# Attention-branch and output weights loaded by casting DMAs, and the gate's factor 0.5 moved to the post norm, in a transformer block on 8 cores

**Trace summary.** How to read it: one execution, slowest core, us unless ns; L and a number is a source line. 1 busy time by engine, 2 the same in 40 slices (tenths; PEclk the granted TensorE clock), 3 DMA queues, 4 the chain that set the end, 5 groups by cost and what they waited for, 6 DMA issues and landing times.

```text
span 2125.2 us, 44446 instructions; the slowest of 8 cores (2118.9 to 2125.2 us)
## 1 busy us (share of the span) xinstructions
PE 1975.7 (93%) x13505; PEld 1141.3 (54%) x13505; DVE 1005.7 (47%) x2552; ACT 838.2 (39%) x1906; POOL 888.7 (42%) x1278
## 2 busy tenths in 40 slices
PE   2787858999999999999999999999999999999998
PEld 1444535666666666666666544444444444444443
DVE  3777766776777767767774221212121222222121
ACT  3677644555555555555554221213122222212111
POOL 2777776666666666666555202020211102020202
PEclk7788878999999999999999999999999999999999
DMA  7545342444444443431221682011121202030201
GB/s 207 152 157 156 114 133 53 81 88 89 84 90 76 91 93 93 93 93 41 73 61 51 207 250 99 21 68 52 50 70 35 85 15 97 9 109 11 80 1 60
DMA packets 102149, 185.23 MB, mean 87 GB/s; under 512 B 8864, under 2 KB 59424, under 8 KB 101792
## 3 DMA queue, kind: packets, MB, share of 16 engines
q1 hardware_dynamic: 76048, 165.09, 24.6%
q0 software_dynamic: 25872, 17.30, 6.6%
HBM read 166.11 MB, written 50.86 MB: 102 GB/s over the span
## 4 chain that ended last, share of the span: by engine, by line
PE 79%; DVE 8%; issue 5%; POOL 3%; ACT 2%; DMA 1%; DVEq 1%; SPq 1%; POOLq 0%; ACTq 0%
PE PS L333 29%; PE PS L1854 29%; PE PS L1897 14%; DVE cacc L1174 2%; PE PS L346 1%; POOL nsc L1546 1%; PE PS L469 1%; DVE cacc L1172 1%; ACT hT L833 1%; PE PS L491 1%; POOL T2g L1552 1%; DMA mergedT<-w_in 1%; PE PS L500 1%; DVE Cst L1195 1%; ACT junkn L915 1%
## 5 line engine op out<-in xcount | busy, mean ns | idle before, releaser
L333 PE MATMUL PS<-hT,arena 128*128 128x256 bf16 (+1 forms) x2816 | 343.2, 276 | 0.6 <-DVE arena L1070 0.5
L1961 DVE TENSOR_TENSOR f_actT<-f_sg,PS 128x512 bf16<-128x512 bf16 x176 | 120.8, 687 | 441.0 <-PE PS L1854 395.7
L333 PE MATMUL PS<-arena,hT 128*128 128x512 bf16 (+2 forms) x1536 | 311.8, 348 | 6.9 <-ACT hT L833 4.4
L1854 PE MATMUL PS<-hT,arena 128*128 128x512 bf16 x1408 | 307.2, 377 | 0.0
L1854 PE MATMUL PS<-f_h2T,arena 128*128 128x512 bf16 x1408 | 306.5, 379 | 0.0
L1897 PE MATMUL PS<-arena,f_actT 128*128 128x512 bf16 x1408 | 305.2, 379 | 0.0
L333 PEld LDWEIGHTS PS<-hT,arena 128*128 128x128 bf16 x2816 | 272.0, 99 | 55.5 <-issue 14.1
L1925 ACT ACTIVATE f_sg<-PS 128x512 bf16<-128x512 f32 x176 | 104.2, 596 | 347.8 <-PE PS L1854 346.8
L1897 PEld LDWEIGHTS PS<-arena,f_actT 128*128 128x128 bf16 x1408 | 137.8, 98 | 166.1
L1854 PEld LDWEIGHTS PS<-f_h2T,arena 128*128 128x128 bf16 x1408 | 137.3, 98 | 163.3
L1854 PEld LDWEIGHTS PS<-hT,arena 128*128 128x128 bf16 x1408 | 134.2, 96 | 165.2
(11 more groups left out here) (170 smaller groups left out, 2879.7 us busy)
## 6 DMA issues: line engine op xcount, KB each, us to landing
arena<-w_bf SPq DMA_DIRECT2D x33, 512.0 KB, 9.4
xb<-xp SPq DMA_DIRECT2D x32, 512.0 KB, 3.9
xb<-xm SPq DMA_DIRECT2D x32, 512.0 KB, 4.7
xr<-xm SPq DMA_DIRECT2D x32, 512.0 KB, 6.8
out<-xr SPq DMA_DIRECT2D x32, 512.0 KB, 5.6
f_xr<-out SPq DMA_DIRECT2D x32, 512.0 KB, 4.1
out<-f_xr SPq DMA_DIRECT2D x32, 512.0 KB, 2.7
f_xh<-out SPq DMA_DIRECT2D x28, 512.0 KB, 6.4
```

Source lines behind the costliest of these rows:

```text
L333: ins = e.matmul(out_ap, lhsT=l, rhs=r, start=(i == 0), stop=(i == n - 1))
L1854: ins = e.matmul(RING[u % NR], lhsT=l, rhs=r, start=(i == 0), stop=(i == n - 1))
L1961: e.tensor_tensor(out=actT[:, jb, :], in0=sg[jb % 2][:], in1=RING[u % NR], op=ALU.mult).then_inc(rfree[u % NR], 1)
```

**Starting point.**

| what | value |
|---|---|
| median of 3 runs | 2124.82 us |
| the profiled execution's own time | 2126.77 us |
| its span on the slowest core | 2125.2 us |
| spans of the 8 cores | 2118.9 to 2125.2 us |
| granted TensorE clock, by core | 0.969 to 0.978 |
| PE (matmul) busy | 1975.7 us, 93% |
| DVE (VectorE) busy | 1005.7 us, 47% |
| ACT (ScalarE) busy | 838.2 us, 39% |
| POOL (GpSimd) busy | 888.7 us, 42% |
| PE share of the chain that ended last | 79% |
| DVE, issue and POOL shares of that chain | 8%, 5% and 3% |
| hardware DMA queue | 165.09 MB, 24.6% of 16 engines' span |
| software DMA queue | 17.30 MB, 6.6% |

**Computes.**

```python
h = rmsnorm(x, norm_pre_mix)
aq, ak, av, mq, mk, mv, mo, mi, mf, gates = split(h @ w_in)
attn_out  = sliding_window_attention(rope(aq), rope(ak), av, sinks)      # (B, S, 512)
mlstm_out = sigmoid(mo) * head_rmsnorm(mlstm(mq, mk, mv, mi, mf), mlstm_head_norm)
g_attn, g_mlstm = split(sigmoid(gates), 2)
merged = g_attn * (attn_out @ w_attn_branch) + g_mlstm * (mlstm_out @ w_mlstm_branch)
x = x + rmsnorm(merged @ w_out, norm_post_mix)
h2 = rmsnorm(x, norm_pre_ffn)
gate, up = split(h2 @ w_ffn_in, 2)
x = x + rmsnorm((silu(gate) * up) @ w_ffn_out, norm_post_ffn)
```

**Patch.** The attention-branch weights (4 pieces of 128x1024) and the output weights (8 pieces) leave the staging path. Twelve casting DMAs, issued by GpSimd one in each of steps 0 to 11, write them as bf16 to where they are used. The mLSTM-branch weights stay on the staging path. With 32 staged pieces in place of 44, all casts are done by step 13, and steps 14 to 16 have none. The attention-branch weights no longer carry the factor 0.5 and the mLSTM-branch weights carry twice what they did, so the merged value is doubled; the output norm takes a quarter of its mean square, and its gain is halved once, on VectorE, before the first use.

```diff
+        w_dir = {"ab": sem("w_direct_ab"), "o": sem("w_direct_o")}
@@ build_program, list of weights
-            for (name, dst, src, nk) in (("ab", Wab, w_ab, 4), ("mb", Wmb, w_mb, 4), ("o", Wo, w_o, 8)):
+            w_mb_v = w_mb.rearrange("(kc p) n -> p kc n", p=128)
+            for kc in range(4):
+                later.append((Wmb[:], w_mb_v[:, kc:kc + 1, :], kc, 1, D, "mb"))
+            w_end["mb"] = (w_cp, len(later))
+            direct = []
+            for (name, dst, src, nk) in (("ab", Wab, w_ab, 4), ("o", Wo, w_o, 8)):
                 sv = src.rearrange("(kc p) n -> p kc n", p=128)
                 for kc in range(nk):
-                    later.append((dst[:], sv[:, kc:kc + 1, :], kc, 1, D, name))
-                w_end[name] = (w_cp, len(later))
+                    direct.append((name, dst[:, kc:kc + 1, :], sv[:, kc:kc + 1, :]))
+                w_end[name] = (w_dir[name], 16 * nk)
...
-                k = min(left - 8, 2)
+                k = min(left, 2)
                 load_at[s] = (NL - left, NL - left + k)
                 left -= k
-            load_at[NP] = (NL - left, NL)
+            assert left == 0
@@ pe_mix, branches
                     if ob == 0:
+                        weights("ab")
                         weights("mb")
@@ sp_mix, first half
-                    if j0 < j1:
+                    if j0 < j1 and j0 + NSTG < NL:
                         load_later(j0 + NSTG)
...
-                    for j in range(j0 + 1, j1):
+                    for j in range(j0 + 1, min(j1, NL - NSTG)):
                         load_later(j + NSTG)
@@ sp_mix, second half
-                    if s == NP:
-                        for j in range(load_at[s][0] + NSTG, NL):
-                            load_later(j)
@@ dve_mix, scale_out
                     if not m:
                         e.wait_ge(gp_in, 16)
+                        after(TS(out=gpost[:], in0=gpost[:], scalar1=0.5, scalar2=None, op0=ALU.mult))
@@ pool_mix
+                def load_direct(i):
+                    name, dst, src = direct[i]
+                    e.dma_start(out=dst, in_=src).then_inc(w_dir[name], 16)
@@ pool_mix, cast
-                        elif name == "mb":
+                        else:
                             ins = TS(out=dst[:, k, :], in0=v[:, q, :], scalar1=hng[:, k:k + 1], scalar2=None, op0=ALU.mult)
-                        else:
-                            ins = TS(out=dst[:, k, :], in0=v[:, q, :], scalar1=0.5 if name == "ab" else 1.0, scalar2=None, op0=ALU.mult)
@@ pool_mix, rstd_o
-                    after(TS(out=r[:, 2:3], in0=r[:, 2:3], scalar1=1.0 / D, scalar2=EPS, op0=ALU.mult, op1=ALU.add))
+                    after(TS(out=r[:, 2:3], in0=r[:, 2:3], scalar1=0.25 / D, scalar2=EPS, op0=ALU.mult, op1=ALU.add))
@@ pool_mix, start
-                TS(out=hng[:], in0=hng[:], scalar1=0.25 * 128.0 ** 0.5, scalar2=None, op0=ALU.mult).then_inc(prep_p, 1)
+                TS(out=hng[:], in0=hng[:], scalar1=0.5 * 128.0 ** 0.5, scalar2=None, op0=ALU.mult).then_inc(prep_p, 1)
@@ pool_mix, end of each step of the first half
                     for j in range(j0 + 1, j1):
                         cast(j)
+                    if 0 <= s < 12:
+                        load_direct(s)
@@ pool_mix, step 16
-                    if s == NP:
-                        for j in range(load_at[s][0], load_at[s][0] + 4):
-                            cast(j)
...
-                    if s == NP:
-                        for j in range(load_at[s][0] + 4, load_at[s][1]):
-                            cast(j)
```

**Outcome.** Run time stayed within half a per cent, down by 0.24%.

The kernel after the change takes 2120.82 us against 2126.23 us for the kernel before (medians of 12 runs each; the runs of before were joined by later ones). The ratio is 0.9976, with a 95% interval of 0.9966 to 0.9985: about 5 us faster, with 3 to 7 possible. Three of the 12 runs of before and five of the 12 after were disturbed by a lower clock on one die; the ratio leaves them out. In the profiled executions the slowest core went from 2125.2 to 2119.2 us and the mean of the 8 cores from 2121.9 to 2117.1 us.

The account below looks back on a forecast made before the run. PE was taken as almost never idle except at the turn of the halves, steps 14 to 16. Waits of 9.6 us, plus 1 for clock, less 1 for the halving, gave about 10 us won: 2115 us, range 2109 to 2121.

Parts of the forecast that it names:

- the main mechanism, a shorter wait in step 16: Step 16, four casts ahead of the cell's scale: without them it starts when its input is ready, 5.1 us won.
- Two terms of the sum, 4.5 us in steps 14 and 15: Step 14, a cast holding back the rotated q, 2.8 us; step 15, a cast delaying the weighted values, 1.7 us.
- perhaps 1 us: PE's clock may fall less after shorter pauses at the turn of the halves, perhaps 1 us more won.
- The late four casts, nothing: Step 16, its other four casts: they end before anything that PE waits for, so given nothing.
- The DMA issues, hidden: 12 issues on GpSimd, 0.89 us each, at a step's end where it waits 1.04 us for ScalarE: should be hidden.
- The strongest way to end slower: Issues not hidden hold back weighted values and state, 1.2 us in each of 12 steps: 14 us lost, 2129 us.
- The halving of the gain, 1 us once: One added VectorE operation that halves the gain, about 1 us, once.

**Why the prediction was about twice too large.**

It gave 2115 us and about 10 us won; measured are 2120.82 us and a ratio of 0.9976, about 5 us. The direction and the main mechanism, a shorter wait in step 16, were right. Two terms of the sum, 4.5 us in steps 14 and 15, were not there, and one small cost was put in the wrong place.

**The main cause of the measured gain.** In step 16, at the turn from the first half of the mixer to the second, four casts of 128x1024 stood on GpSimd ahead of the scale of the mLSTM cell, for whose outcome PE waits. With them gone, PE's pause went from 11.25 to 5.80 us. With those four casts alone put back, and none of the loads, the kernel took 2126.73 us, ratio to before 1.0005 (0.9995 to 1.0016): all of the gain hangs on their place. The prediction gave 5.1 us for them, and 5.4 us were measured at the pause. It took the start of the scale, 309.91 us, less the end of its input, 304.78 us. Both ends moved a little, and nearly cancelled: beside the cast, the small VectorE operation ahead of that input had taken 0.98 us, so without the cast the input came earlier and the scale began at 304.06 us; but the scale then took 1.44 us in place of 1.02, for a reason that no run shows.

**What came with it.** Over the same matmuls, the 44 us behind the pause, TensorE's granted clock rose from 0.80 to 0.85, which is 1.7 us where "perhaps 1 us" was forecast. With the four casts put back, 1.55 us of it went again. The half-clock stretch began inside PE's pause in both kernels, at 307.7 and 307.9 us, and lasted 13.7 us with the pause of 11.25 us and 6.8 us with the one of 5.80 us; but most of the difference fell into the pause itself, where it costs nothing. Of the 1.7 us 0.3 came from that stretch, 0.5 from the next one, and 0.9 from a third, of 3.4 us at 345 us, that the changed kernel lacks. A clock that gives back more was not to be had by filling the pause with matmuls that do no useful work: the ratio stayed 0.9976, as one stretch of 6.8 us became three of 3.4. The Trainium skill, TensorE: Matmul & The Clock Gate, section "What's actually happening", says that the clock is at half rate by default and that activity releases it; the traces agree in that both stretches began while PE stood idle and the longer pause had the longer one.

**The step that failed: 2.8 us and 1.7 us in steps 14 and 15.** The prediction subtracted the length of a cast that stood in the chain of waits in step 14, and PE's wait behind a cast in step 15. Together 4.5 us; measured are 0.1 us over both steps. With casts put back in those steps alone the kernel kept its time, ratio 0.9979 (0.9969 to 0.9989), and five of six cores lost 0.15 us there. In step 14 the cast's place in the chain was real, but a second wait stood close behind it. PE of the kernel before waits 4.73 us for the rotated q and then 1.04 us for Rm, which VectorE makes in a row of small operations:

```profile
274.79 0.58 PE L371 MATMUL PS<-idb_s,qkr 128*128 128x128 bf16 x4 [4.73 <-POOL qkr L1505]
...
277.41 0.59 PE L399 MATMUL PS<-Rm,sel_s 128*128 128x20 f32 x2 [1.04 <-DVE Rm L1155]
```

and PE of the kernel after waits 1.90 us and then 3.71 us:

```profile
272.07 0.38 PE L377 MATMUL PS<-idb_s,qkr 128*128 128x128 bf16 x4 [1.90 <-POOL qkr L1512]
...
277.30 0.59 PE L405 MATMUL PS<-Rm,sel_s 128*128 128x20 f32 x2 [3.71 <-DVE Rm L1159]
```

The 2.7 us were won and lost within 5 us. In step 15 the reading itself was wrong. The wait of 1.71 us named GpSimd's weighted values, and a cast ran just before the first of them, but they waited for ScalarE as well. PE's wait ends with the second of two such operations. The kernel before:

```profile
282.01 1.05 POOL L1493 TENSOR_TENSOR arena<-arena,ew 128x516 bf16<-128x516 bf16 x1
...
284.02 1.05 POOL L1493 TENSOR_TENSOR arena<-arena,ew 128x516 bf16<-128x516 bf16 x1
```

and the kernel after, with no cast there:

```profile
281.99 1.05 POOL L1500 TENSOR_TENSOR arena<-arena,ew 128x516 bf16<-128x516 bf16 x1 [3.75 <-ACT arena L843]
...
283.98 1.05 POOL L1500 TENSOR_TENSOR arena<-arena,ew 128x516 bf16<-128x516 bf16 x1
...
285.28 0.30 PE L421 MATMUL PS<-arena,ktm 128*64 128x129 bf16 x4 [1.69 <-POOL arena L1500]
```

The wait is 1.69 us. Ahead of the first operation GpSimd had been idle for 3.75 us, until ScalarE was done, and began at 281.99 us; before it began at 282.01 us, right behind the cast, which had merely filled its idle time. The second began at 283.98 and 284.02 us.

**The late four casts, nothing.** Nearly right: put back alone they left the time as it was (ratio 0.9976), and moved PE by 0.57 us. They delayed PE through no result of theirs but by slowing one small VectorE operation, 0.73 us for 0.17.

**The DMA issues, hidden.** The prediction held the 12 issues on GpSimd to be hidden in waits, and in steps 0 to 11 no cost is seen, as far as a scatter of some 1 us between cores lets one see. An issue takes 0.64 us in most steps, not 0.89, and GpSimd's wait for ScalarE behind it shrinks from 1.04 us to 0.46:

```profile
132.70 0.64 POOL L1465 DMA_DIRECT2D arena<-w_o  x1
133.81 0.18 POOL L1485 TENSOR_SCALAR xrs<-xst 128x1 f32<-128x1 f32 x1 [0.46 <-ACT arena L829]
```

The strongest way to end slower, issues that are not hidden, did not come about there. It did, in part, when they were issued three at a time in steps 12 to 15: 3.7 us were lost in steps 14 and 15, 1.0 us by the time of the second wait of step 14 and 2.7 us at half clock behind it.

**The halving of the gain, 1 us once.** The size came out right by luck, and the place is wrong. The prediction took it as the length of one VectorE operation. That operation takes 0.68 us and costs 0.2 us where it stands, but from 400 to 1100 us all kernels with it took 1.0 us more than the kernel before, and the kernel without it 0.0 us more; why it costs the other 0.8 us stays open. Without it the end of the mixer also lost a half-clock stretch, 1.5 us, which the kernel before has.

**The sum.** 5.4 + 1.7 + 0.1 - 1.0 = 6.2 us between 240 and 1100 us, the part of the profile where cores and kernels can be compared closely (6.3 us before rounding). The rest, 1.4 us more at the start and 0.4 us behind 1100 us, brings the mean of the six compared cores to 4.5 us; over all eight cores the mean span fell by 4.9 us, from 2121.92 to 2117.07. Other kernels with the same first steps lack the 1.4 us, so it is probably no part of the change. The measured interval, 3 to 7 us, holds all of these numbers.

**What to carry to other kernels.**

A piece of work in the chain of waits is worth its length only up to the next wait of the engine that matters: look at that engine's following waits, and subtract only what the second one leaves. When a cast seems to hold up the operation behind it, check when that operation's other inputs arrive. And where PE pauses for some microseconds, count the matmuls behind the pause at both clocks, because a shift of one wait by some microseconds can move whole half-clock stretches in or out, as happened here behind the pause (1.7 us), in steps 14 and 15 (2.7 and 2.9 us) and at the end of the mixer (1.5 us). The mean clock of a window hides this: a half-clock stretch costs only where PE has work in it.

**What the runs showed of the hardware.**

- A GpSimd cast of 128x1024 from float32 to bf16 (2.8 us) can slow a small VectorE operation beside it: 0.98 and 1.05 us on 128x4, and 0.73 us on 128x8, where 0.16 and 0.17 us are usual, on all eight cores each time. Each of the three ended 1.05 to 1.13 us after a cast had begun. Most VectorE operations beside casts keep their time: of 74 that began during one of the 16 such casts on core 7 of the kernel before, three were clearly longer than usual. A cast of that kernel and the operation that it slowed:

```profile
303.45 2.77 POOL L1470 TENSOR_SCALAR arena<-xr 128x1024 bf16<-128x1024 f32 x1
303.53 0.98 DVE L1262 TENSOR_TENSOR nsc<-nst,e1q 128x4 f32<-128x4 f32 x1 [1.32 <-ACT nst L916]
304.62 0.16 DVE L1263 SCALAR_TENSOR_TENSOR nsc<-nsc,nst 128x4 f32<-128x4 f32 x1
```

  The Trainium skill, SBUF — State Buffer, section "SBUF: two separate sides", describes a port pair that VectorE and GpSimd share under an exclusive lock held for a whole instruction, taken by VectorE operations in a 2-port mode or with two SBUF inputs. The trace agrees only in part: the operation of 0.98 us reads two tiles of SBUF and was held up, but it ended at 304.51 us, while the cast ran to 306.22 us, and the next one, with two tiles of SBUF too, took its usual 0.16 us inside the same cast. The copy on negm has one SBUF input, and no run shows its mode.
- The pattern of the clock repeats to 0.1 us on all cores of a kernel once the mixer's second half nears, though the cores start apart by microseconds: before had half clock at the same six places from step 14 to 17 on each of the six cores. One core of one kernel left its pattern, and that cost it 2.9 of the 3.2 us that it lost.
- One VectorE operation executed once, near 400 us, moved later matmuls by small jumps hundreds of microseconds behind it, 1.0 us in all. The runs show that it is the cause, and not by which way.
